# Seven products instead of eight in four of eight sets, with the post-norm weight moved to the last block

**Profile.** How to read it: one execution, slowest core, us unless ns; L and a number is a source line. 1 busy time by engine, 2 the same in 40 slices (tenths; PEclk the granted TensorE clock), 3 DMA queues, 4 the chain that set the end, 5 groups by cost and what they waited for, 6 DMA issues and landing times.

```text
span 1511.5 us, 21429 instructions
## 1 busy us (share of the span) xinstructions
PE 1498.8 (99%) x7032; PEld 1233.4 (82%) x7032; DVE 1038.6 (69%) x1297; ACT 898.3 (59%) x1216; POOL 99.9 (7%) x148
## 2 busy tenths in 40 slices
PE   8999999999999999999999999999999999999998
PEld 7888888888888888888888888888888888787886
DVE  5665479889888896566554555455457986978955
ACT  6644476666766666676764454466667654655543
POOL 0000020111201110000001001000000000000000
PEclk9999999999999999999999999999999999999999
DMA  9565556565665655555566555555546866565656
GB/s 326 173 193 167 185 171 202 184 195 176 184 191 183 188 172 194 184 188 189 186 210 196 175 171 179 167 183 175 170 153 208 265 209 222 182 223 167 223 189 243
DMA packets 86715, 292.56 MB, mean 194 GB/s; under 512 B 9976, under 2 KB 13312, under 8 KB 86528
## 3 DMA queue, kind: packets, MB, share of 16 engines
q1 hardware_dynamic: 78480, 280.27, 57.5%
q10 hardware_dynamic: 8176, 11.54, 2.3%
HBM read 287.56 MB, written 4.20 MB: 193 GB/s over the span
## 4 chain that ended last, share of the span: by engine, by line
PE 98%; DVE 1%; issue 0%; ACT 0%; POOL 0%; ACTq 0%; DVEq 0%; POOLq 0%
PE main L375 25%; PE main L377 25%; PE main L376 25%; PE main L656 3%; PE main L658 3%; PE main L657 3%; PE side L656 3%; PE side L658 2%; PE side L657 2%; PE main L416 1%; PE main L562 1%; PE side L503 1%; PE main L514 1%; PE side L426 1%; PE main L564 1%; PE side L595 0%
## 5 line engine op out<-in xcount | busy, mean ns | idle before, releaser
L1187 DVE TENSOR_TENSOR w_lo<-w_raw,w_hi 128x1024 fp32r<-128x1024 f32 x407 | 499.3, 1231 | 378.2 <-ACT w_hi L760 376.9
L760 ACT ACTIVATE w_hi<-w_raw 128x1024 fp32r<-128x1024 f32 x407 | 427.7, 1057 | 369.7 <-PE main L377 349.9
L375 PE MATMUL main<-w_hi,acts 128*128 128x512 f32 x1640 | 646.9, 394 | 0.0
L377 PE MATMUL main<-w_hi,acts 128*128 128x512 f32 x1640 | 638.9, 390 | 0.0
L376 PE MATMUL main<-w_lo,acts 128*128 128x512 f32 x1640 | 638.4, 389 | 0.0
L375 PEld LDWEIGHTS main<-w_hi,acts 128*128 128x128 f32 x1640 | 308.0, 188 | 66.1 <-issue 3.7
L377 PEld LDWEIGHTS main<-w_hi,acts 128*128 128x128 f32 x1640 | 307.8, 188 | 64.8
L376 PEld LDWEIGHTS main<-w_lo,acts 128*128 128x128 f32 x1640 | 308.1, 188 | 62.5
L774 ACT ACTIVATE w_hi<-w_raw 128x1024 fp32r<-128x1024 f32 x75 | 79.6, 1062 | 84.5 <-PE side L658 70.7
L1664 DVE TENSOR_TENSOR w_lo<-w_raw,w_hi 128x1024 fp32r<-128x1024 f32 x75 | 89.9, 1221 | 20.5 <-ACT w_hi L774 20.5
L656 PE MATMUL main<-w_hi,acts 128*128 128x512 f32 x156 | 60.9, 390 | 0.0
(11 more groups left out here) (342 smaller groups left out, 1412.2 us busy)
## 6 DMA issues: line engine op xcount, KB each, us to landing
w_raw<-in_wall SPq DMA_DIRECT2D x463, 512.0 KB, 3.5
scr<-in_wall SPq DMA_DIRECT2D x36, 512.0 KB, 5.3
cross<-in_wall SPq DMA_DIRECT2D x12, 512.0 KB, 5.6
br<-in_x SPq DMA_DIRECT2D x16, 256.0 KB, 7.1
w_raw<-in_wglu SPq DMA_DIRECT2D x8, 512.0 KB, 3.4
out<-br SPq DMA_DIRECT2D x5, 512.0 KB, 2.7
br<-in_gpost ACTq DMA_DIRECT2D x8, 256.0 KB, 4.2
vals<-in_x ACTq DMA_DIRECT2D x8, 256.0 KB, 4.9
```

Of the source, the lines that this page charges most:

```text
L375: pe.matmul(main[:, bank0 + a, :], u_h, wh, start=(k == 0), stop=False)
L377: mm = pe.matmul(main[:, bank0 + a, :], u_l, wh, start=False, stop=(k == NK - 1))
L760: act.activation(w_hi[:, c % RING, :], w_raw[:, c % RING, :], ACT.Copy).then_inc(hi_ready, 1)
L1187: dve.tensor_tensor(w_lo[:, c % RING, :], w_raw[:, c % RING, :], w_hi[:, c % RING, :].bitcast(F32), ALU.subtract).then_inc(lo_ready, 1)
```

**Starting point.**

| | before |
|---|---|
| device time, median of 3 | 1512.98 us (1512.94 to 1513.95) |
| the profiled execution's own time | 1513.18 us |
| its span in the profile | 1511.5 us |
| TensorE matmul busy over the span | 1498.8 us (99%) |
| VectorE busy over the span | 1038.6 us (69%) |
| ScalarE busy over the span | 898.3 us (59%) |
| 1230 to 1250 us, sets in turn: TensorE, VectorE, ScalarE busy | 20.00, 17.28, 11.49 us |
| 1270 to 1290 us, a pair's end: TensorE, VectorE, ScalarE busy | 19.54, 13.39, 8.10 us |
| TensorE waits from 1160 us on | 2.0 us on `br` by `own_sum`, 0.8 us on `w_lo` |

**Task.**

```python
mixed = jnp.concatenate([o_fox, o_sb, o_ssm, o_lru], axis=-1) @ w_out   # (256, 4096) @ (4096, 4096), f32
return h + rmsnorm(mixed, g_post)
...
y = xf * lax.rsqrt(jnp.mean(xf * xf, axis=-1, keepdims=True) + RMS_EPS)
return (y * g.astype(jnp.float32)).astype(x.dtype)
```

**Patch.** Set 6 becomes a seven-product set too, so that seven-product and plain sets take turns (44 operations in a pair instead of 41). The comb tiles for sets 4 and 6 lie where the weight `g_post` lay, and they are made in the block before; so `g_post` is loaded in the last block, and it is multiplied onto the seven blocks of columns there, in eight pieces beside chunks 8 to 15, instead of pair by pair. The last plain set takes its chunks by columns, second block first. The sums of a pair's results come at other places: `shared_sums` after the last operation of the pair, and the four `own_sum`s one by one in the next pair's first set. Half of the late load of `x` goes into the last pair. `PAIR_RING` stays `RING` (4 slots).

```diff
-S_SETS = (0, 2, 4)
+S_SETS = (0, 2, 4, 6)
+COMB_SETS = (4, 6, 0, 2)
+PAIR_RING = RING
...
+def plain_slot(t, i):
+    return (i + KC) % RING if t == SETS - 1 else i
...
-                  scr_r[:, 0:2048].rearrange("p (m n) -> p m n", n=T)]
+        comb_r = [y_vals[:, :, :].rearrange("p a (m n) -> p (a m) n", n=T), br_r[:, 32:48, :]]
...
-        COMB_AT = {4: 0, 7: 1, 10: 2}
+        COMB_AT = {(B_OUT - 1, 9): 0, (B_OUT - 1, 12): 1, (B_OUT, 4): 2, (B_OUT, 7): 3}
...  (TensorE, first set of a pair)
                 if first:
                     if p > 0:
                         pe.wait_ge(p1_out, p)
-                        pe.wait_ge(s_sum, p * 4)
                 pair_product(m + B11, ...)
...
                 if first and p > 0:
-                    pe.wait_ge(c_sum, 4 * p - 1)
+                    pe.wait_ge(c_sum, 4 * p - 3)
                 pair_product(m + B22, comb_parts(t, 3), P3_BANK, first, False).then_inc(w_used, 1)
-                if first and p == 0:
-                    pe.wait_ge(at_o, 2 * FT)
+                if first:
+                    if p == 0:
+                        pe.wait_ge(at_o, 2 * FT)
+                    else:
+                        pe.wait_ge(s_sum, 4 * p)
                 pair_product(m + T1, comb_parts(t, 0), P5_BANK, first, last).then_inc(w_used, 1)
-                if first and p == 0:
-                    pe.wait_ge(bank_free, IN_FREE + TT)
+                if first:
+                    if p == 0:
+                        pe.wait_ge(bank_free, IN_FREE + TT)
+                    else:
+                        pe.wait_ge(c_sum, 4 * p - 1)
                 pair_product(m + B21, mixed_parts(k0 + KC, 0), P2_BANK, first, False).then_inc(w_used, 1)
                 pair_product(m + T3, ...)
                 pair_product(m + T2, ...)
+                if first and p > 0:
+                    pe.wait_ge(c_sum, 4 * p)
                 pair_product(m + T4, mixed_parts(k0 + KC, 1), P4_BANK, first, False).then_inc(w_used, 1)
...  (VectorE)
-                dve.wait_ge(w_used, OPS0 + p * PAIR_OPS + SET0[SETS - 1] + 2 * n + 2)
+                dve.wait_ge(w_used, OPS0 + p * PAIR_OPS + SET0[SETS - 1] + 2 * (1 - n) + 2)
                 dve.wait_ge(s_sum, 4 * p + 4)
                 part = mixed[:, a, pair_cols(p, n)]
                 dve.tensor_tensor(part, bank, part, ALU.add).then_inc(c_sum, 1)
...
+            def weigh(n):
+                a, lo = n // 4, n % 4 * 2 * BLK
+                hi = min(lo + 2 * BLK, D - BLK)
                 dve.wait_ge(g_in, 16 * FT)
+                dve.tensor_tensor(mixed[:, a, lo:hi], mixed[:, a, lo:hi], g_rows[:, lo:hi],
+                                  ALU.mult).then_inc(weighed, 1)
...
             for p in range(N_PAIRS):
                 for i in range(PAIR_OPS):
                     m = p * PAIR_OPS + i
-                    if i == B21 and p > 0:
-                        own_sum(p - 1, 1, 0)
                     if m >= LEAD:
                         low_pair(m)
                     if i == B22 and p > 0:
+                        own_sum(p - 1, 1, 0)
+                    if i == T1 and p > 0:
+                        own_sum(p - 1, 1, 1)
+                    if i == B21 and p > 0:
                         own_sum(p - 1, 0, 0)
+                    if i == T3 and p > 0:
                         own_sum(p - 1, 0, 1)
-                    if i == B21 and p > 0:
-                        own_sum(p - 1, 1, 1)
                     if i == SET0[5] and p > 0:
-                        weigh_pair(p - 1)
-                    if i == SET0[6]:
-                        shared_sums(p)
+                        add_squares(p - 1)
+                shared_sums(p)
             for c in range(CH):
+                low_out(c)
+                if c == 2:
+                    own_sum(N_PAIRS - 1, 1, 0)
+                    own_sum(N_PAIRS - 1, 1, 1)
                 if c == 3:
-                    own_sum(N_PAIRS - 1, 1, 0)
-                low_out(c)
-                if c == 1:
                     own_sum(N_PAIRS - 1, 0, 0)
                     own_sum(N_PAIRS - 1, 0, 1)
-                if c == 3:
-                    own_sum(N_PAIRS - 1, 1, 1)
-                if c == 8:
-                    weigh_pair(N_PAIRS - 1)
+                if c == 7:
+                    add_squares(N_PAIRS - 1)
+                if c >= 8:
+                    weigh(c - 8)
```

More of the change, by code:

```diff
@@ L76, in op_place @@
     return p, t, i - SET0[t]
+def plain_slot(t, i):
+    return (i + KC) % RING if t == SETS - 1 else i
 def raw_last_op(t, j):
-    return SET0[t] + ({0: T1, 1: T4, 2: T3, 3: T2}[j] if t in S_SETS else j)
+    return SET0[t] + ({0: T1, 1: T4, 2: T3, 3: T2}[j] if t in S_SETS else plain_slot(t, j))
 def hybrid_trunk(nc, x, par, bt, ct, wfg, wglu, wri, gpost, wall, out):
@@ L96, in hybrid_trunk @@
         w_lo = sb("w_lo", [P, RING, CW], F32R)
+        with nc.sbuf_tensor("br_r", [P, 6 * FT, T], F32R) as br_r:
+            pass
         br = sb("br", [P, 6 * FT, T])
@@ L130, in hybrid_trunk @@
         raw_two.append(cross[:, :, :].rearrange("p j t -> p (j t)"))
-        comb_r = [y_vals[:, :, :].rearrange("p a (m n) -> p (a m) n", n=T),
-                  scr_r[:, 0:2048].rearrange("p (m n) -> p m n", n=T)]
-        comb_sums = scr[:, 4096:5120].rearrange("p (j k n) -> p j k n", j=4, k=KC)
+        comb_r = [y_vals[:, :, :].rearrange("p a (m n) -> p (a m) n", n=T), br_r[:, 32:48, :]]
+        comb_sums = scr[:, 3072:4096].rearrange("p (j k n) -> p j k n", j=4, k=KC)
         P1_BANK, P3_BANK, P5_BANK, P2_BANK = main[:, 2, :], main[:, 3, :], side[:, 2, :], main[:, 0, :]
@@ L137, in hybrid_trunk, with split_slot, out_slot @@
         junk = later[:, :].bitcast(BF16)
+        def split_slot(m):
+            s = m % PAIR_RING
+            return w_hi[:, s, :], w_lo[:, s, :]
+        def out_slot(c):
+            return (N_PAIR_OPS + c) % RING
         def raw_at(t, j):
@@ L247, in hybrid_trunk @@
         comb_sum, comb_hi, comb_lo = sem("comb_sum"), sem("comb_hi"), sem("comb_lo")
+        weighed = sem("weighed")
         raw_x = [sem(f"raw_x{n}") for n in range(RING)]
@@ L327, in load_set @@
             def load_set(p, t):
-                for j in range(RING) if p == 0 and t == 0 else (0, 2, 3, 1):
+                for j in (0, 1, 2, 3) if p == 0 and t == 0 else (2, 3, 0, 1) if t == SETS - 1 else (0, 2, 3, 1):
                     if t >= 2:
@@ L651, in pair_product @@
                 pe.wait_ge(lo_ready, OPS0 + m + 1)
-                s = m % RING
+                hi, lo = split_slot(m)
                 for kk in range(KC):
                     u_h, u_l = parts(kk)
-                    wh, wl = w_hi[:, s, kk * BLK:(kk + 1) * BLK], w_lo[:, s, kk * BLK:(kk + 1) * BLK]
+                    wh, wl = hi[:, kk * BLK:(kk + 1) * BLK], lo[:, kk * BLK:(kk + 1) * BLK]
                     pe.matmul(bank, u_h, wh, start=(first and kk == 0), stop=False)
@@ L674, in strassen_set @@
                         pe.wait_ge(p1_out, p)
-                        pe.wait_ge(s_sum, p * 4)
                 pair_product(m + B11, mixed_parts(k0, 0), P1_BANK, first, last).then_inc(w_used, 1)
                 if p == 0:
-                    pe.wait_ge(comb_lo, 4 * S_SETS.index(t) + 4)
+                    pe.wait_ge(comb_lo, 4 * COMB_SETS.index(t) + 4)
                 if first and p > 0:
-                    pe.wait_ge(c_sum, 4 * p - 1)
+                    pe.wait_ge(c_sum, 4 * p - 3)
                 pair_product(m + B22, comb_parts(t, 3), P3_BANK, first, False).then_inc(w_used, 1)
-                if first and p == 0:
-                    pe.wait_ge(at_o, 2 * FT)
-                pair_product(m + T1, comb_parts(t, 0), P5_BANK, first, last).then_inc(w_used, 1)
-                if first and p == 0:
-                    pe.wait_ge(bank_free, IN_FREE + TT)
+                if first:
[3 more added lines that the diff above has]
+                        pe.wait_ge(s_sum, 4 * p)
+                pair_product(m + T1, comb_parts(t, 0), P5_BANK, first, last).then_inc(w_used, 1)
+                if first:
[3 more added lines that the diff above has]
+                        pe.wait_ge(c_sum, 4 * p - 1)
                 pair_product(m + B21, mixed_parts(k0 + KC, 0), P2_BANK, first, False).then_inc(w_used, 1)
@@ L695, in plain_set @@
                 last = t == SETS - 1
-                if t == 1 and p > 0:
-                    pe.wait_ge(c_sum, 4 * p)
-                for j in range(RING):
+                for i in range(RING):
+                    j = plain_slot(t, i)
                     k = k0 + j % 2 * KC
@@ L701, in plain_set @@
                     top, low = (P2_BANK, P4_BANK) if j < 2 else (P3_BANK, X22_BANK)
-                    pair_product(m + j, mixed_parts(k, 0), top, False, done)
-                    pair_product(m + j, mixed_parts(k, 1), low, t == 1 and j == 2, done).then_inc(w_used, 1)
+                    pair_product(m + i, mixed_parts(k, 0), top, False, done)
```

(131 more changed lines are left out.)

**Forecast.** TensorE was taken to set the out projection's time, standing only at pair starts. From 1512.98 us, less 4.1 for removed matmuls, plus 2.2 for stalls, came 1511.1 us; predicted 1511 us, range 1508 to 1515.

**After the run.** About level: a run takes 0.21% more time than it did.

The changed kernel takes 1516.48 us (median of 17 runs, 1515.65 to 1517.87) against 1513.42 us before (17 runs, 1512.56 to 1514.15). The ratio is 1.0021, 95% interval 1.0014 to 1.0027: slower by 3.1 us, where 1.9 us faster had been forecast.

The account below looks back on a forecast made before the run.

Parts of the forecast that it names:

- The step that failed: Weighing in the last block and two combs a block earlier: fall where VectorE has slack, counted as nothing.
- The matmuls removed: Out projection, set 6: 48 to 42 matmuls in each of three pairs, 18 x 0.226 = 4.1 us less.
- The turn of seven-product and plain sets: Within pairs: 15 VectorE operations, some 18 us, against 20.3 us of TensorE, so no stalls.
- VectorE's first low part: At a pair start: the next first low part starts 5.5 us ahead of TensorE, not 6.8.
- A stall of 2.3 us: Starts of pairs two and three: bank sum for the fourth operation late, some 2.3 us per start, 1.1 more than now.
- The loss at two pair starts: Starts of pairs two and three: 1.1 us more stall each, twice, 2.2 us given back.
- the two reasons given for it: At a pair's end: one plain set to recover in, not three; four shared sums, about 2.9 us, come there too.
- The forecast's way to slower: Recovery fails: pair starts stand 5 us, new 1 us stalls in the combs' block, 1517.5 us; slower by over 0.2%: 0.11.

**Why the prediction was wrong.**

**The main cause.** The change makes the activation sums (combs) of two of the four seven-product sets one block earlier, in the last gate block, the one ahead of the out projection. ScalarE's copies of them stand in its queue ahead of the copy that empties that block's PSUM bank. That copy came 4.30 us late (1162.22 instead of 1157.92 us); it had about 0.06 us to spare. TensorE stood 4.0 us, the granted clock fell to 0.50, and the next twelve matmuls took 5.26 us instead of 2.76 us. In all, the first pair began 6.82 us later than before. With the two combs moved into the block after, the other two three chunks later, and nothing else changed, the kernel took 1510.40 us, 0.22% less than the kernel before.

**The step that failed** is the one that set the cost of making two combs a block earlier at nothing, because VectorE had slack there. It was wrong in two ways. It asked one engine only: what reached TensorE was ScalarE's queue at the end of that block, and the prediction took no row from there. And the slack was not there: in the 14 us ahead of the copy VectorE was busy 12.73 us and ScalarE 12.82 us in the kernel before. VectorE's lateness counted through ScalarE's queue, which waited 2.08 us for its sums. With the sums left in the gate block and only the second set's copies and low parts moved behind the gate rows, the kernel took 1511.26 us and TensorE stood 0.53 us there.

**A second piece was not in any estimate:** that a wait of 4 us costs more than 4 us. The lower clock after it added 2.6 us (6.82 less 4.24). The kernel before with eleven extra ScalarE copies at the same place, and no other change, lost 5.9 us, with a wait of 3.9 us and the same low clock; so this does not hang on the combs.

**What held.** The matmuls removed were forecast to be worth 18 x 0.226 = 4.1 us; with three sets and all the rest of the change, all combs in the first out block, the kernel took 1514.32 us, 3.9 us more than with four. The turn of seven-product and plain sets was forecast to run without stalls, and TensorE waits in the pairs only at their starts. VectorE's first low part was forecast to lead TensorE by 5.5 us at a pair start, and led by 5.6 us. A stall of 2.3 us was forecast there and 1.83 us was measured; before it was 1.16 us. The loss at two pair starts is thus 1.3 us, not 2.2 us. Of the two reasons given for it one falls: the stall does not come from the missing plain sets, for with three seven-product sets the wait is the same 3.4 us in all. The other, that the shared sums now come at the pair's end, fits the trace, where they stand right ahead of that first low part. But the change moves the other sums and the last set's order too, and which of these moves costs how much was not tried.

**The sum with the cause put in:** 1513.42 less 4.1 for the matmuls, plus 1.3 at the pair starts, plus 6.8 between the blocks, is 1517.4 us; measured 1516.48. Of the rest, 0.3 us is the first pair's start, where the wait for a low part fell from 0.8 to 0.5 us; and the pieces are read from two executions that lie 3.8 us apart, where the medians lie 3.1 us apart. The forecast's way to slower was stalls of 5 us at pair starts and 1 us in the block with the combs: the second place was near the right one, but neither size was.

**What to carry to other kernels.**

When work is moved to an earlier stage, look at each engine's queue at that stage's end and ask what stands behind the moved work: here a PSUM copy with about 0.06 us to spare stood behind 3.1 us of copies and a 2.1 us wait for another engine. Read the busy share over the stretch where the work will stand, not over the span: ScalarE was busy 59% of the span and 92% of the 14 us ahead of that copy. The gap between the end of the copy and the next use of its bank shows the slack directly. Let work that waits for another engine follow the copy that frees a bank, not precede it: here that alone, with the second set's low parts, brought the kernel to 1511.26 us, within 0.9 us of the 1510.40 us with no combs in the gate block.

**What the runs showed of the hardware.**

- TensorE standing for 3.9 to 4.0 us between matmuls brought the granted clock from 1.00 to 0.50 in both kernels where it happened, for some 5 us of work after it (427 ns from start to start instead of 227 ns). The stand of about 0.5 us between the same blocks did not lower it, nor did those of 1.2 to 1.8 us at pair starts, where the stretches of 2 us show 1.00. The 3.9 us at the start of every kernel, before the first matmul, are recorded at 1.00, so the fall is shown for a stand between matmuls alone.
- The price of the wait was 6.82 us in the profiled execution, of which 2.50 us fell on the first chunk's twelve matmuls at the lower clock: over half as much again as the wait itself.
- A ScalarE copy of 128x512 out of PSUM took 0.67 us, and TensorE's first matmul into the bank started 0.14 us after its end in the three kernels in which it waited for that copy.
